# Memory statistics and key/value evictions moved among the gate strips, attention two gates later

### Which function is being tuned?

```python
def reference(x, mem, ...):
    h = rms_norm(x, attn_norm_g)
    q_a, k_a, v_a, z_b, q_m = jnp.split(h @ w_in, IN_SPLITS, axis=-1)
    q_a, k_a = rope(q_a, positions), rope(k_a, positions)
    o_a = swa_sink_attention(q_a, k_a, v_a, swa_sinks)      # window of two chunks of 64
    o_b = spatial_gating(jax.nn.gelu(z_b), ...)
    mem_n = rms_norm(mem, mem_norm_g)                       # mem: 256 tokens x 1024
    k_m, v_m = jnp.split(mem_n @ w_mem_kv, 2, axis=-1)      # each 256 x 256
    o_m = memory_cross_attention(q_m, k_m, v_m)
    gates = jax.nn.sigmoid(h @ w_gate + b_gate)             # three gates of 1024 columns
    merged = sum over branches of gates[i] * (o_i @ w_branch_i)
    x = x + merged @ w_out
    x = x + jnp.square(jax.nn.relu(rms_norm(x, ffn_norm_g) @ w_ff1)) @ w_ff2
    return rms_norm(x, final_norm_g)
```

### Which lines change?

- `ATTEND` goes from 0 to 2: every slot of attention, spatial gating and cross-attention comes two gate strips later.
- ScalarE's squares of the memory tokens go behind the memory-query evictions, and its high parts of the tokens behind `split_hi(11)` and `split_hi(13)`. VectorE's low parts, folds and the turning of keys and queries each come later too; the last two steps of the queries come in gate slots 0 and 1.
- `token_stat` of memory is issued ahead of gate strip 1 and `spread` ahead of gate strip 3, both into bank 4. The key strips now go to bank 6 and stay there with the values in bank 5 until VectorE evicts them in gate slots 6 and 8.
- The DMA of the small constants and the memset on them come later.

```diff
@@ -43,7 +43,7 @@
 
 FIRST, TOGETHER = 4, 4
 BLOCK = TH + TOGETHER * P
-ATTEND = 0
+ATTEND = 2
 Q_S, V_S, U_S, Z_S, QM_S = 4, 5, 6, 8, 10
 PROJ, MEM_STRIPS, GATES, BRANCH, OUT, QUARTERS = 12, 4, 24, 8, 8, 4
 MEM0 = PROJ
@@ -159,7 +159,7 @@
         early_loaded, rest_loaded = (sem(n) for n in ("early_loaded", "rest_loaded"))
         names = """half_hi half_lo w_hi w_lo strip_done act_evicted dve_evicted setup hb_ready power_set warm_set
             x_hi h_ready x_squared x_sum x_stat x_ms x_rstd x_rows_ready x_spread x_rstd_ready
-            mem_hi mem_ready mem_squared mem_sum mem_stat mem_ms mem_rstd mem_rows_ready mem_spread mem_rstd_ready
+            mem_hi mem_ready mem_squared mem_sum mem_stat mem_ms mem_rstd mem_rows_ready mem_spread mem_rstd_ready mem_evicted
             angle_step angle trig rope_scaled q_scaled k_swapped k_step k_ready q_swapped q_step q_ready
             v_turned v_copied z_step z_y_ready z_tanh z_ready
             ln_stat ln_var ln_step ln_rstd ln_x ln_gx ln_ready sgu_mixed sgu_bias sgu_o sgu_hi sgu_ready
@@ -181,7 +181,7 @@
         hidden = lambda q: (M_hi, M_lo) if q % 2 == 0 else (O_hi, O_lo)
 
         def dve_evictions(s):
-            return s - V_S + 1 - (MEM0 - QM_S if s >= MEM0 else 0)
+            return s - V_S + 1 - (GATE0 - QM_S if s >= GATE0 else 0)
 
         y_part = lambda j: x2[:, j // 2, 512 * (j % 2):512 * (j % 2 + 1)]
 
@@ -209,7 +209,7 @@
                 sp.dma_start(mem_x[:, part], memT[:, part]).then_inc(mem_loaded[j], 16)
                 load(10 + j)
             for s in range(12, FF0 + 4):
-                if s == 14:
+                if s == 26:
                     sp.dma_start(C[:], small[:, :]).then_inc(rest_loaded, 16)
                 load(s)
             sp.wait_ge(sig["turned"], NCH + NT)
@@ -245,7 +245,7 @@
                 if s <= U_S:
                     pe.wait_ge(sig["act_evicted"], {V_S: 2, U_S: 1}[s])
                     return
-                last = s - 4 if s - 2 in (Z_S, Z_S + 1, MEM0, MEM0 + 1) else s - 2
+                last = s - GATE0 + QM_S if s in (GATE0, GATE0 + 1) else s - 4 if s - 2 in (Z_S, Z_S + 1) else s - 2
                 if QM_S <= last < MEM0:
                     pe.wait_ge(sig["act_evicted"], last - QM_S + 6)
                 else:
@@ -331,24 +331,16 @@
                 by_token(Z_S + j, j, bank(4), H_both, TH, HALO)
             proj(QM_S)
             proj(QM_S + 1)
-            pe.wait_ge(sig["mem_sum"], 3)
-            pe.wait_ge(sig["x_rstd_ready"], 1)
-            token_stat(mem_sq, bank(2), (0, P), sig["mem_stat"])
             pe.wait_ge(sig["v_copied"], 1)
             for j in range(2):
                 by_token(MEM0 + j, j, bank(5), M_both, MEM, 0, sig["mem_ready"])
-            pe.wait_ge(sig["mem_rows_ready"], 1)
-            pe.wait_ge(sig["act_evicted"], 4)
-            spread(mem_rows, bank(3), (0, P), sig["mem_spread"])
-            for s in range(MEM0 + 2, GATE0):
-                bank_free(s)
-                strip(s, bank(s % 2, MEM), M_both, MEM, 0, MEM)
+            for j in range(2):
+                strip(MEM0 + 2 + j, bank(6, MEM, j * MEM), M_both, MEM, 0, MEM)
 
             def swa_scores(n):
                 if n == 0:
                     pe.wait_ge(sig["k_ready"], 1)
                     pe.wait_ge(sig["q_ready"], 1)
-                    pe.wait_ge(sig["mem_rstd_ready"], 1)
                 for c in (0, 2, 1, 3):
                     kv, pair = c // 2, c % 2
                     rows = slice(CH * kv, CH * kv + CH)
@@ -358,6 +350,8 @@
 
             def swa_turn(n):
                 pe.wait_ge(sig["p_ready"], (n + 1))
+                if n == 0:
+                    pe.wait_ge(sig["mem_rstd_ready"], 1)
                 for c in range(4):
                     last = turn(bank(4)[:, c * P:(c + 1) * P], probs[n % 2][:, c * P:(c + 1) * P])
                 last.then_inc(sig["turned"], 1)
@@ -374,6 +368,7 @@
 
             def sgu():
                 pe.wait_ge(sig["ln_ready"], NT)
+                pe.wait_ge(sig["setup"], 2)
                 pe.wait_ge(sig["v_copied"], 1)
                 for gr in range(4):
                     o0 = CH * (gr % 2)
@@ -386,7 +381,7 @@
             def mem_scores(t):
                 if t == 0:
                     pe.wait_ge(sig["act_evicted"], 7)
-                    pe.wait_ge(sig["dve_evicted"], dve_evictions(GATE0 - 1))
+                    pe.wait_ge(sig["mem_evicted"], 4)
                 for h in range(4):
                     rows = slice(CH * (h % 2), CH * (h % 2) + CH)
                     last = pe.matmul(scores[:, place(h), :], qm[rows, (h // 2) * T + t * P:(h // 2) * T + (t + 1) * P],
@@ -421,6 +416,14 @@
                 for n in range(NCH):
                     if g == 3 * n + ATTEND:
                         swa_scores(n)
+                if g == 1:
+                    pe.wait_ge(sig["mem_sum"], 3)
+                    pe.wait_ge(sig["act_evicted"], 5)
+                    token_stat(mem_sq, bank(4), (0, P), sig["mem_stat"])
+                if g == 3:
+                    pe.wait_ge(sig["mem_rows_ready"], 1)
+                    pe.wait_ge(sig["mem_ms"], 1)
+                    spread(mem_rows, bank(4), (0, P), sig["mem_spread"])
                 if g == 14 + ATTEND:
                     sgu()
                 for t in range(NT):
@@ -617,19 +620,11 @@
             act.wait_ge(sig["x_spread"], 1)
             act.activation(x_rstd_bc[:], bank(2, TH), ACT.Copy).then_inc(sig["x_rstd_ready"], 1)
             split_hi(9)
-            for j in range(2):
-                mem_squares(j)
-            for k in range(3):
-                mem_hi(k)
             split_hi(10)
-            for j in range(2, 4):
-                mem_squares(j)
-            for k in range(3, 6):
-                mem_hi(k)
             split_hi(11)
             act.wait_ge(sig["v_turned"], 1)
             act.activation(v_tok[:], bank(5), ACT.Copy).then_inc(sig["v_copied"], 1)
-            for k in range(6, KC):
+            for k in range(4):
                 mem_hi(k)
             split_hi(12)
             act.wait_ge(sig["angle"], 1)
@@ -638,18 +633,18 @@
             act.wait_ge(sig["trig"], 2)
             act.activation(COS[:], turns[:], ACT.Sin, bias=col(C_HALFPI), scale=-1.0).then_inc(sig["trig"], 1)
             split_hi(13)
+            for k in range(4, KC):
+                mem_hi(k)
             split_hi(14)
             evict_qm(0)
+            for j in range(2):
+                mem_squares(j)
             split_hi(15)
             evict_qm(1)
-            act.wait_ge(sig["mem_stat"], 1)
-            mean_square(bank(2, MT), ST_MEM_MS, MT, sig["mem_ms"])
-            split_hi(16)
-            split_hi(17)
-            act.wait_ge(sig["mem_spread"], 1)
-            act.activation(mem_rstd_bc[:], bank(3, MEM), ACT.Copy).then_inc(sig["mem_rstd_ready"], 1)
-            split_hi(18)
-            split_hi(19)
+            for j in range(2, 4):
+                mem_squares(j)
+            for s in range(16, 20):
+                split_hi(s)
             act.wait_ge(sig["hb_ready"], 1)
 
             def gelu_tanh():
@@ -725,6 +720,12 @@
                         swa_exps(n + 1) if n + 1 < NCH else mem_exps(0)
                     if g == 3 * n + 4 + ATTEND:
                         swa_o(n)
+                if g == 0:
+                    act.wait_ge(sig["mem_stat"], 1)
+                    mean_square(bank(4, MT), ST_MEM_MS, MT, sig["mem_ms"])
+                if g == 2:
+                    act.wait_ge(sig["mem_spread"], 1)
+                    act.activation(mem_rstd_bc[:], bank(4, MEM), ACT.Copy).then_inc(sig["mem_rstd_ready"], 1)
                 if g == 3 + ATTEND:
                     gelu_tanh()
                 if g == 14 + ATTEND:
@@ -941,37 +942,42 @@
                     dve.tensor_scalar(st[:, ST_QSCALE:ST_QSCALE + NT], st[:, ST_RSTD + 1:ST_RSTD + 1 + NT], SCALE, None,
                                       ALU.mult).then_inc(sig["q_scaled"], 1)
                 split_lo(s + LO_AHEAD)
-                if s == Z_S + 1:
-                    for i in range(3):
-                        mem_fold(i)
                 if s in (U_S, Z_S):
                     angles(0 if s == U_S else 1)
+                if s == Z_S + 1:
+                    for k in range(4):
+                        mem_low(k)
                 if s == QM_S:
                     scale_angles()
-                if s == QM_S + 1:
+                if s in (QM_S, QM_S + 1):
+                    for k in range(4 + 2 * (s - QM_S), 6 + 2 * (s - QM_S)):
+                        mem_low(k)
+            for j in range(MEM_STRIPS):
+                split_lo(MEM0 + j + LO_AHEAD)
+                if j == 0:
+                    mem_fold(0)
+                if j == 1:
+                    mem_fold(1)
+                    mem_fold(2)
+                if j == 2:
                     turn_keys()
-                if s in (U_S + 1, Z_S + 1, QM_S):
-                    first = (U_S + 1, Z_S + 1, QM_S).index(s) * 3
```

(48 more changed lines are left out.)

### What does the profiler show before the change?

The page is one execution under the profiler, slowest core; times in us unless marked ns, Lnnn a source line. Parts: engine busy times, 40 slices in busy tenths (PEclk is TensorE's granted clock), DMA queues, the critical chain, the costliest instruction groups (busy, mean ns, idle before and its releaser), DMA issues.

```text
span 382.7 us, 6071 instructions; the slowest of 8 cores (378.1 to 382.7 us)
## 1 busy us (share of the span) xinstructions
PE 368.9 (96%) x2369; PEld 331.1 (87%) x2369; DVE 269.9 (71%) x407; ACT 211.9 (55%) x366; POOL 26.2 (7%) x37
## 2 busy tenths in 40 slices
PE   8999779999999999999999999999999999999993
PEld 6999778999999999997888888888888888888882
DVE  2985699778788745999988774488555884388653
ACT  4964853865765654354666764466435654365531
POOL 0050020000200000652000000000000000000000
PEclk9999989999999999999999999999999999999998
DMA  7979745354534355444685677456764666645503
GB/s 198 312 237 266 282 148 184 117 163 163 166 120 156 113 166 179 151 164 147 197 259 173 185 215 218 150 182 172 253 205 127 199 184 245 188 138 195 168 2 110
DMA packets 19500, 68.85 MB, mean 180 GB/s; under 512 B 2256, under 2 KB 2384, under 8 KB 19472
## 3 DMA queue, kind: packets, MB, share of 16 engines
q1 hardware_dynamic: 19008, 67.51, 55.9%
q0 software_dynamic: 320, 0.69, 0.6%
q10 hardware_dynamic: 144, 0.26, 0.2%
HBM read 66.72 MB, written 1.05 MB: 177 GB/s over the span
## 4 chain that ended last, share of the span: by engine, by line
PE 77%; DMA 8%; DVE 5%; issue 4%; POOL 3%; ACT 2%; SPq 1%; POOLq 0%; DVEq 0%; ACTq 0%
PE PS L460 19%; PE PS L461 9%; PE PS L231 7%; PE PS L529 7%; PE PS L531 7%; PE PS L530 7%; PE PS L232 7%; PE PS L233 7%; DMA mem_x<-memT 4%; DMA RAW<-weights 4%; POOL z_raw L1255 1%; PE PS L274 1%; DVE W_lo L804 1%; POOL z_raw L1253 1%; SPq L201 1%
## 5 line engine op out<-in xcount | busy, mean ns | idle before, releaser
L804 DVE TENSOR_TENSOR W_lo<-RAW,W_hi 128x1024 fp32r<-128x1024 f32 x116 | 144.6, 1248 | 38.4 <-ACT W_hi L557 38.1
L557 ACT ACTIVATE W_hi<-RAW 128x1024 fp32r<-128x1024 f32 x116 | 122.3, 1056 | 81.0 <-PE PS L531 43.0
L460 PE MATMUL PS<-H,W_hi 128*128 128x512 f32 x256 | 90.7, 399 | 0.0
L461 PE MATMUL PS<-H,W_lo 128*128 128x256 f32 x256 | 72.0, 281 | 0.0
L231 PE MATMUL PS<-H,W_hi 128*128 128x256 f32 (+1 forms) x240 | 69.9, 291 | 1.7 <-DVE W_lo L804 1.7
L232 PE MATMUL PS<-H,W_hi 128*128 128x256 f32 (+1 forms) x240 | 68.2, 284 | 0.0
L233 PE MATMUL PS<-H,W_lo 128*128 128x256 f32 (+1 forms) x240 | 68.1, 284 | 0.0
L460 PEld LDWEIGHTS PS<-H,W_hi 128*128 128x128 f32 x256 | 48.2, 188 | 11.8
L231 PEld LDWEIGHTS PS<-H,W_hi 128*128 128x128 f32 x240 | 46.0, 191 | 4.8 <-issue 4.2
L461 PEld LDWEIGHTS PS<-H,W_lo 128*128 128x128 f32 x256 | 48.4, 189 | 0.1
L232 PEld LDWEIGHTS PS<-H,W_hi 128*128 128x128 f32 x240 | 46.0, 192 | 0.0
(11 more groups left out here) (188 smaller groups left out, 615.7 us busy)
## 6 DMA issues: line engine op xcount, KB each, us to landing
RAW<-weights SPq DMA_DIRECT2D x116, 512.0 KB, 4.2
XW<-xw SPq DMA_DIRECT2D x7, 416.0 KB, 9.0
mem_x<-memT SPq DMA_DIRECT2D x2, 512.0 KB, 12.6
yT<-G SPq DMA_DIRECT2D x3, 256.0 KB, 2.8
C<-small SPq DMA_DIRECT2D x1, 640.0 KB, 12.3
XW<-XW POOLq DMA_DIRECT2D x4, 128.0 KB, 9.9
mem_x<-gfin SPq DMA_DIRECT2D x1, 512.0 KB, 6.8
XW<-xw SPq DMA_DIRECT2D x1, 448.0 KB, 4.0
```

The source lines that it names most:

```text
L460: pe.matmul(out, wh, src[:, k, :, :].rearrange("p v t -> p (v t)"), start=start, stop=False)
L461: return pe.matmul(out[:, 0:T], wl, src[:, k, 0, :], start=False, stop=stop)
L557: act.activation(W_hi[s % W_SLOTS][:], RAW[s % RAW_SLOTS][:], ACT.Copy).then_inc(sig["w_hi"], 1)
L804: dve.tensor_tensor(lo[:], raw, f32(hi[:]), ALU.subtract).then_inc(sig["w_lo"], 1)
```

### How fast was the old version?

| what | before |
|---|---|
| time, three runs | 384.3 us (384.29 to 384.87) |
| the profiled execution: its own time, and the span of its slowest core | 384.56 us, 382.7 us |
| spans of the 8 cores | 378.1 to 382.7 us |
| PE busy | 368.9 us (96%) |
| DVE busy, ACT busy | 269.9 us (71%), 211.9 us (55%) |
| from 80 to 90 us, among the gate strips | PE busy 10.00 us, 84 matmuls, granted clock 1.00 |
| `mem_x<-memT`, 2 DMAs of 512 KB | 12.6 us median from issue to landing |

### What was predicted before the run?

TensorE was taken to bound the kernel nearly everywhere, but to be starved where the change acts. The sum was 5.2 - 2 - 1.8 = 1.4 us gained, a little more if waits overlap; likeliest 382.7 us, range 380.2 to 385.2 us.

### Faster or slower?

Change in run time: -0.43%.

The changed kernel takes 383.28 us (median of 7 executions, 382.51 to 383.94) against 384.69 us of the kernel before beside it: a ratio of 0.9957, with a 95% interval of 0.9941 to 0.9974, so 1.0 to 2.3 us faster. The likeliest time named was 382.7 us.

A forecast was written before the change was run, and what follows sets the result against it.

The forecast's parts named there:

- The 2.5 us wait for the last fold goes.: Between 40 and 50 us TensorE idles 2.5 us for the last fold of the squares; the change removes this outright.
- Of the 1.7 us that TensorE waited for the low part of strip 11, 1 us goes.: Strip 11, between 40 and 50 us: ScalarE no longer stands between the strip and its load, regaining 1 of 1.7 us.
- The clock falls behind the fold's wait, and the 1.7 us that this costs come back.: In the 10 us after 50 us TensorE's clock averages 0.83; its 1.7 us return if no new wait comes.
- its way to the slower side: The new stalls make the clock fall twice, 1.7 us each, giving 386.0 us; slower by over 0.2%: 0.22.
- About 2 us of new waits inside the value strips.: VectorE, full, makes memory low parts 4 to 7 later while TensorE's value strips want them: about 2 us lost.
- A wait of 1.8 us for the queries' last step.: Before strip 2 TensorE waits for gate strip 1's eviction and the queries' last step: about 1.8 us of certain idleness.
- waits that overlap: Among the value strips new waits may overlap, making the gain a little more than 1.4 us.

### Why the sum came out right, though its terms were off

The main cause of the gain is the placing of memory's statistics. Before, TensorE stood for up to 2.5 us ahead of memory's value strips, waiting for VectorE's last fold of the squares of the memory tokens, and on three of the four cores that waited 2.0 us or more, the slowest among them, its clock was at half for a further stretch behind that. The change took this away. With the squares, folds and their sum over partitions alone put back, the ratio to the kernel before was 1.0003 (95% interval 0.9976 to 1.0030), where the changed kernel had 0.9957 (0.9941 to 0.9974) and, timed again, 0.9976 (0.9943 to 1.0008). The second timing overlaps it, so this pair alone would not do. The clear one is that of two kernels, timed apart but each beside the kernel before, in which TensorE no longer waits for the queries: there the same step took the ratio from 0.9897 (0.9881 to 0.9912) to 0.9967 (0.9932 to 1.0002), which costs 0.7%, 2.7 us.

The rest of the change nearly cancels. The shift of the attention by two gate strips, alone in the kernel before, gave 0.9979 (0.9949 to 1.0009), so at most a part of the gain. The queries' last step, which the change put behind the eviction of gate strip 1, cost 0.6%. What the later high parts of the memory tokens, the key strips' stay in bank 6 and the later DMA of the small constants are worth was not measured one by one.

The forecast added up terms of the slowest core, core 6: 2.5 + 1.0 + 1.7 us gained, 2 + 1.8 us lost. Point by point:

- *The 2.5 us wait for the last fold goes.* Right for the slowest core. But it was a quantity of each core: 2.5 us on cores 0, 5 and 6, 2.0 on 3, 1.4 on 2, 0.7 on 4, none on 1 and 7. It followed, roughly, ScalarE's own wait for the memory tokens, whose squares stood ahead of strip 11's high part in its order: 6.2 us in all on core 6, 3.4 to 4.4 us on cores 0, 3 and 5, 1.8 to 2.6 us on the others. So the change could help the cores that were late and not those that were early: cores 1 and 7 became 0.4 and 1.6 us slower. The time is that of the slowest, so a term read from the slowest core was the right one to use here.
- *Of the 1.7 us that TensorE waited for the low part of strip 11, 1 us goes.* Mis-sized: all of it went. Strip 11 started at 44.5 us on core 6 before and at 42.7 after; on the other cores, which never had more than 0.2 us of this wait, it started at 42.1 to 43.1 us in both. That ScalarE's wait for the tokens caused it fits (6.2 us on that core) but isn't shown: with the squares put back, and 2.6 to 4.8 us of that wait, no core waited for strip 11.
- *The clock falls behind the fold's wait, and the 1.7 us that this costs come back.* Right for the place: that fall stood on cores 0, 3 and 6 and is gone. It was priced a little too high, since a fall costs 1.4 us by the start of the last gate strip. And on the cores that set the time it didn't stay away: in the changed kernel the clock falls behind the wait for the queries, on 2 of 8 cores in one execution and 4 of 8 in another. In the first these were the two that ended last, 380.8 and 380.9 us against at most 380.0 on the others. Such falls were not new (cores 1 and 2 of the kernel before had them, behind the same wait); what is new is that they now hit cores that end last. The forecast had this only as its way to the slower side, priced at two falls; one fall on some cores is what happens.
- *About 2 us of new waits inside the value strips.* 0.8 to 1.7 us on seven cores, none on core 4. The mechanism given, that VectorE is full and makes the memory tokens' low parts behind other work, held; but no single piece sets it. Making these low parts before the scaling of the angles moved 0.8 us of wait out of one stretch of 4 us and 0.6 us into the next, and the time was the same (ratio 0.9896 against 0.9897).
- *A wait of 1.8 us for the queries' last step.* 1.7 us on each of eight cores, from an eviction of 0.42 us and a step of 1.22 us. It was order alone: with the step moved into the slot before, the kernel took 379.73 us, ratio 0.9897. What the forecast left out is that the kernel before already waited for the same step, 0.7 us on the slowest core and 1.8 us on five others, a wait which the profile names "issue". Counted against it, the new wait cost the slowest core 1.0 us and those five nothing.

So the gain of core 6 was forecast too small by 0.7 us for strip 11 and 0.8 us for the queries, and by 0.3 us for the waits in the value strips (1.7 us on it, not 2); against this stands the fall of the clock, 0.3 us too dear. With the measured terms the sum for core 6 is 2.5 + 1.7 + 1.4 - 1.7 - 1.0 = 2.9 us; its span went from 382.7 to 380.0 us, 2.7 us, and not 1.4. The time followed another core all the same, one with a fall of the clock behind the queries' wait, which no term held, 0.9 us later. That 383.28 us came so near to 382.7 is in part luck: errors that made the gain of one core too small and one that left out what the other cores suffer nearly cancelled. (The sum of 1.4 us, taken from 384.3 us, gives 382.9 us; the likeliest time adds 0.2 us for waits that overlap, without a row for it.)

That the same wait drops the clock on some cores and not on others, and on other cores in the next execution, is what the traces show. In the kernel before, core 5 waited 2.5 us for the fold and 1.8 us for the queries, and its clock never fell in this stage. The Trainium skill, "TensorE: Matmul & The Clock Gate", Part 1 on the HAM clock gate, says that the window over which TensorE's activity is watched is free-running and doesn't reset when a kernel starts. If so, the same pause can be counted or not according to where it lands, and the traces fit that: 1.7 us of waiting on all cores, and the fall on 2 of 8, then on 4 of 8. No run here shows the window itself.

### What carries over to other kernels?

When work is moved among slots of several in-order engines, check for each consumer which slot its last producer sits in: here one piece of 1.2 us, put behind an eviction that itself waits for TensorE, cost 0.6%, and moving one call took it back. On a program whose time is that of its slowest core, read a wait on all cores before pricing its removal: 2.5 us on three cores and nothing on two others gave a gain in the slowest core and, with the new waits, a loss in the fastest. And "issue" ahead of an instruction that has semaphores to wait for should be looked up: here a VectorE step of 1.22 us ended 0.1 us before the instruction began, and with the attention shifted away from it the wait was gone.

### What did the runs show of the hardware?

- A single wait of 1.7 us was enough for TensorE's clock to fall to half (1.2 instead of 2.4 GHz), though not always: it did on 2 and on 4 of 8 cores in two profiles of the changed kernel, and core 5 of the kernel before kept its full clock behind 2.5 us. Each such fall cost another 1.4 us. Removing the wait shortened the way from the first product of gate strip 0 to that of the last gate strip from 84.5 to 82.6 us, 1.9 us, on a core without a fall and from 85.9 us, 3.3 us, on a core with one; in the kernel's time it was 2.3 us.
- While VectorE was full (9.7 of 10 us between 50 and 60 us), two orders of its pieces took the same time (ratios 0.9896 and 0.9897), although one had its first wait 0.8 us shorter.
